# Start, feed-forward ends, final norm and stores of a streaming encoder step on eight cores: several orders changed at once

## The chip, the cores and the metric

The kernel runs on one Trainium2 chip, on all 8 of its cores. Every core runs the same program on its own share of the tokens, and the cores exchange nothing. The metric is the time of one execution in device microseconds (us), taken on the slowest core.

## The reference, cut to what matters

One inference step of a small hybrid model (width 1024, two layers) for a new stream of 512 tokens and 64 new tokens of a running stream. All arithmetic is float32.

```python
# layer 0: mLSTM + gated feed-forward with a causal convolution of width 3
proj = rmsnorm(x, g_norm) @ w_in            # q, k, v, output gate o, two gates per head
x = x + mlstm(proj) @ w_out
x = x + conv_ffn(x)                         # (gelu(conv(a)) * val) @ w_down, [a, val] = rmsnorm(x) @ w_up
kv = rmsnorm(x, g_kv_norm) @ w_kv           # shared keys and values
# layer 1: stick-breaking attention over cached and new keys + the same feed-forward
x = x + attention(rmsnorm(x, g) @ w_sb_q, [cache_k, k], [cache_v, v]) @ w_sb_o
x = x + conv_ffn(x)
y = rmsnorm(x, g_final)
```

## The kernel before

**Work of a core.** A core handles a window of 128 tokens at the end of a stretch of 512. It goes through "run A" (layer 0 and the shared keys) and "run B" (layer 1 and the output `y`). After both, each engine loads a flag from SBUF and branches (`both_paths`): if the short attention window was not enough, a long general path follows. With these inputs it is not taken, and the branch jumps over its code to the end of the program.

**Weights.** Weights come as blocks of 512 KB. SyncE (SP in the profile) issues their loads in the order of use into a ring of 13 slots, `wraw`; a load waits until the block 13 places earlier has been split or multiplied. For the keys, the values and the feed-forward, a block is split: ScalarE (ACT) copies it to a rounded high half `whi` (L1037), VectorE (DVE) subtracts to get the low half `wlo` (L1317), and TensorE (PE) multiplies three times (high by high, high by low, low by high) in the fp32r format. There are 4 slots for split blocks. All other products are plain float32 matmuls, which the trace records as two matmuls each.

**The start.** PE first runs `WARM = 9` dummy float32 matmuls (L1010). SP issues `gain`, then the first pair of rows of tiles of x (`xraw`, 512 KB), the first key block in two halves, and then pairs of x and key blocks in turn. For each of the 8 tiles `m` of x, ACT writes the high half `xhl` (L1121) and also squares the tile (L1130), with weight copies in between; DVE writes the low half (L1443), and adds the squares one after another into `rstd_t` (L1438). Before the fourth key block, PE multiplies that sum with a matrix of 1/1024 (L786) to get the mean squares, from which ACT and DVE make the roots.

**The feed-forward.** It goes over 11 groups `g`. For a group PE computes `U` (four split up blocks, L695 to L697), ACT scales it to `tok` (L1098), PE transposes it (L705), DVE runs the convolution (L1385 to L1397), ACT the gelu (L1088), DVE multiplies to `hid` (L1407), and ACT and DVE split that to `hb` (L1105, L1415). The down products of a group come two groups later: an even block `f` is split (L718 to L720), an odd one is plain (L716), and each has two column halves `c`, which add up in two PSUM banks, `y[0]` and `y[1]`. The last four down blocks, 18 to 21, are run for `c = 0` first and then for `c = 1`; the last two of them need `hid` of the last group. In run B, x itself is added into the `y` banks by 8 matmuls with the identity (`x_added`, L1002), which `begin()` runs behind the first up block. In run A, ACT copies `y` to `ytok` (L1209), PE transposes it back (`y_turned`, L751), and DVE adds it to x (L1614).

**The end.** For each half of `y` ACT takes the squares with their sum (L1287), and DVE multiplies the half by the final gain (L1712). Then follow the mean (L1716), Ln and Exp on ACT (L1289, L1290), a refining step on DVE (L1721, L1722), and two scalings by the root on DVE (L1726). SP stores one half (L591) and ACT the other (L1292); SP waits for both stores and only then reaches the branch (L536).

**Loads by GpSimd (POOL).** The cache tiles `kc` and `vc` are loaded behind the output projection of run A, with the store of the state `c` behind them (L1775, L1776, L1779); `gfin`, the final gain, behind the output projection of run B (L1804).

## Time and profile before

| | us |
|---|---|
| time, median of 3 runs (lowest to highest) | 437.32 (436.86 to 437.38) |
| the profiled execution's own time | 439.3 |
| its span on the slowest core, core 3 (all cores: 433.3 to 437.5) | 437.5 |
| busy in that span: PE / DVE / ACT / POOL | 412.5 / 271.8 / 231.7 / 13.1 |

The span reaches from the first to the last instruction of a core. The profiled execution took 1.8 us more than its longest span and 2.0 us more than the median of the runs. Times in rows are us from the start of the core's span; "idle before" is how long the engine had stood idle before a row, with what released it.

### The profile page before, as it was taken

How to read it: one execution, taken by the hardware profiler on the slowest of the kernel's cores; microseconds unless marked ns; L12 is line 12 of the kernel's file. 1: busy time of each engine (PE TensorE's matmuls, PEld its weight loads, DVE VectorE, ACT ScalarE, POOL GpSimd, SP SyncE). 2: the span in 40 equal slices, each digit the busy share in tenths (PEclk: the TensorE clock that was granted, in tenths of full speed). 3: DMA queues.
4: the chain of work that ended last, by engine and by line, in shares of the span. 5: the costliest groups of instructions: out<-in, count | busy, mean ns of one | idle time of the engine just before them, and what ended most of it. 6: DMA issues, size and time to landing. Idle time of an engine off the chain costs nothing.

```text
span 437.5 us, 5937 instructions; the slowest of 8 cores (433.3 to 437.5 us)
## 1 busy us (share of the span) xinstructions
PE 412.5 (94%) x2147; PEld 327.1 (75%) x2147; DVE 271.8 (62%) x518; ACT 231.7 (53%) x382; POOL 13.1 (3%) x32
## 2 busy tenths in 40 slices
PE   3999999999999989999999899999999999999980
PEld 3776878899989767777766699767987677677750
DVE  4935656014366799999897211044748998999842
ACT  2925435030545876676774360054558767667731
POOL 3200010000000100000000000000000000000000
PEclk9999999999999999999999999999999999999996
DMA  7999457043668999999999999975899999999701
GB/s 189 305 311 305 147 133 241 14 131 121 194 190 260 264 315 335 336 305 337 342 328 309 335 322 347 283 266 191 228 233 290 337 314 335 323 342 313 267 7 53
DMA packets 32340, 111.49 MB, mean 255 GB/s; under 512 B 3848, under 2 KB 5144, under 8 KB 32304
## 3 DMA queue, kind: packets, MB, share of 16 engines
q1 hardware_dynamic: 30560, 105.98, 76.0%
q0 software_dynamic: 1600, 4.79, 3.8%
q8 instruction: 19, 0.31, 0.3%
q10 hardware_dynamic: 144, 0.26, 0.2%
q14 instruction: 17, 0.14, 0.1%
HBM read 109.14 MB, written 1.89 MB: 254 GB/s over the span
## 4 chain that ended last, share of the span: by engine, by line
PE 81%; DVE 6%; DMA 5%; ACT 4%; issue 2%; SPq 0%; ACTq 0%; DVEq 0%
PE banks L653 16%; PE banks L716 7%; PE banks L695 7%; PE banks L697 7%; PE banks L696 7%; PE banks L770 5%; PE banks L771 5%; PE banks L772 5%; DMA wraw<-in_down 3%; PE banks L678 3%; ACT whi L1037 2%; PE banks L718 2%; PE banks L705 2%; PE banks L720 2%; PE banks L719 2%
## 5 line engine op out<-in xcount | busy, mean ns | idle before, releaser
L1317 DVE TENSOR_TENSOR wlo<-wraw,whi 128x1024 fp32r<-128x1024 f32 x121 | 144.8, 1221 | 19.1 <-ACT whi L1037 15.8
L1037 ACT ACTIVATE whi<-wraw 128x1024 fp32r<-128x1024 f32 x121 | 126.5, 1052 | 42.0 <-PE banks L697 39.3
L695 PE MATMUL banks<-whi,xf 128*128 128x512 f32 x176 | 77.0, 438 | 0.4 <-DVE wlo L1317 0.4
L697 PE MATMUL banks<-whi,xf 128*128 128x512 f32 x176 | 69.8, 396 | 0.0
L696 PE MATMUL banks<-wlo,xf 128*128 128x512 f32 x176 | 69.8, 396 | 0.0
L770 PE MATMUL banks<-whi,xhl 128*128 128x512 f32 x96 | 39.8, 415 | 5.5 <-DVE wlo L1329 5.5
L695 PEld LDWEIGHTS banks<-whi,xf 128*128 128x128 f32 x176 | 33.2, 188 | 11.9 <-issue 5.1
L716 PE MATMUL banks<-wraw,hid 128*128 128x512 f32 x88 | 42.0, 593 | 0.0
L696 PEld LDWEIGHTS banks<-wlo,xf 128*128 128x128 f32 x176 | 33.2, 189 | 10.7 <-issue 3.8
L697 PEld LDWEIGHTS banks<-whi,xf 128*128 128x128 f32 x176 | 33.1, 188 | 8.1
L771 PE MATMUL banks<-wlo,xhl 128*128 128x512 f32 x96 | 39.0, 406 | 0.0
L772 PE MATMUL banks<-whi,xhl 128*128 128x512 f32 x96 | 38.8, 404 | 0.0
L653 PE MATMUL banks<-xn,wraw 128*128 128x128 f32 x256 | 29.2, 275 | 0.0
L653 PEld LDWEIGHTS banks<-xn,wraw 128*128 128x128 f32 x256 | 29.1, 192 | 0.1
L770 PEld LDWEIGHTS banks<-whi,xhl 128*128 128x128 f32 x96 | 18.7, 195 | 10.6 <-issue 6.0
L718 PE MATMUL banks<-whi,hb 128*128 128x512 f32 x44 | 20.2, 459 | 3.8 <-DVE hb L1415 2.5
L771 PEld LDWEIGHTS banks<-wlo,xhl 128*128 128x128 f32 x96 | 18.7, 195 | 4.6 <-issue 0.2
L772 PEld LDWEIGHTS banks<-whi,xhl 128*128 128x128 f32 x96 | 18.7, 195 | 4.6
L716 PEld LDWEIGHTS banks<-wraw,hid 128*128 128x128 f32 x88 | 15.2, 190 | 9.2 <-issue 8.6
L1088 ACT ACTIVATE gel<-acc,par 128x128 f32<-128x128 f32 x44 | 15.0, 388 | 12.5 <-DVE acc L1397 12.5
L1098 ACT ACTIVATE tok<-banks,rstd 128x512 f32<-128x512 f32 x22 | 15.0, 683 | 5.5 <-PE banks L697 5.5
L720 PE MATMUL banks<-whi,hb 128*128 128x512 f32 x44 | 17.6, 400 | 0.0
(225 smaller groups left out, 538.5 us busy)
## 6 DMA issues: line engine op xcount, KB each, us to landing
wraw<-in_up SPq DMA_DIRECT2D x88, 512.0 KB, 10.3
wraw<-in_down SPq DMA_DIRECT2D x44, 512.0 KB, 12.6
wraw<-in_wv SPq DMA_DIRECT2D x8, 512.0 KB, 21.4
wraw<-in_wo SPq DMA_DIRECT2D x8, 512.0 KB, 5.3
wraw<-in_wout SPq DMA_DIRECT2D x8, 512.0 KB, 4.7
wraw<-in_wka SPq DMA_DIRECT2D x8, 512.0 KB, 16.6
wraw<-in_wqb SPq DMA_DIRECT2D x8, 512.0 KB, 9.6
wraw<-in_wva SPq DMA_DIRECT2D x8, 512.0 KB, 8.5
```

The source lines that it names most:

```text
L653: ins = mm(out, wraw[:, b % NRAW, k * P:(k + 1) * P], src[:, k0 + k, :], start=(first and k == 0), stop=(last and k == n - 1))
L695: mm(out, xf[:, i, 0, :], hi, start=(i == 0), stop=False)
L696: mm(out, xf[:, i, 0, :], lo, start=False, stop=False)
L697: ins = mm(out, xf[:, i, 1, :], hi, start=False, stop=(i == KT - 1))
L716: return mm(y[c], hid[:, g % 3, 1, :], wraw[:, b % NRAW, cols], start=False, stop=(f == FT - 1))
L718: mm(y[c], hb[:, g % 3, 0, :], hi, start=first, stop=False)
L720: return mm(y[c], hb[:, g % 3, 1, :], hi, start=False, stop=False)
L770: mm(outs[t], xhl[:, k, 0, toks], hi, start=(k == 0), stop=False)
L771: mm(outs[t], xhl[:, k, 0, toks], lo, start=False, stop=False)
L772: ins = mm(outs[t], xhl[:, k, 1, toks], hi, start=False, stop=(k == KT - 1))
L1037: a(whi[:, s % NSP, :], wraw[:, c % NRAW, :], ACT.Copy).then_inc(w_high, 1)
L1317: v.tensor_tensor(wlo[:, s % NSP, :], wraw[:, c % NRAW, :], fb(whi[:, s % NSP, :]), ALU.subtract).then_inc(w_split, 1)
```

## The change

1. At the start: ACT runs a small Copy before it waits for any load; the first tile of x has a load and a semaphore of its own (`x_first`), issued ahead of the first key half, and the second tile follows that half; the 8 squares on ACT and the 7 adds on DVE stand behind all high and low halves of x and the first four key blocks; `WARM` goes from 9 to 12.
2. Last down blocks: blocks 18 and 19 are run for both halves before 20 and 21 (in run A, block 19's second half comes behind the end of `y[0]`, ahead of the transposes).
3. `x_added` goes from the first group to the third (`g == LAG`, behind its second up block).
4. The final norm: ACT takes Ln straight from the second half's sum (the first half's, with 1/1024 and epsilon, is its bias); the refining step is folded; ACT scales the first half and DVE the second, straight from PSUM.
5. Both stores of `y` are issued by SP, behind its branch.
6. `kc`, `vc` and what stands behind them on POOL wait for the last convolution of run A's feed-forward; `gfin` waits for the ninth convolution of run B's.

```diff
-WARM = 9
+WARM = 12
@@ sync
-                    x_pair(0)
                     if r == 0:
+                        dma.dma_start(xraw[:, 0, :], A["x_now"][0, :, 0, :]).then_inc(x_first, 16)
                         dma.dma_start(wraw[:, 0, 0:512], A["wk"][0, :, 0:512]).then_inc(half_loaded, 16)
+                        dma.dma_start(xraw[:, 1, :], A["x_now"][0, :, 1, :]).then_inc(x_loaded[0], 16)
                         dma.dma_start(wraw[:, 0, 512:D], A["wk"][0, :, 512:D]).then_inc(w_loaded[0], 16)
...
                     load_blocks(r, 0, NB)
-
-                    dma.wait_ge(y_ready, 2 * B_NO[r] + 1)
-                    dma.dma_start(O["y"][:, 0:512], y2[:, 0:512]).then_inc(y_stored, 16)
-                    dma.wait_ge(y_stored, 32 * (B_NO[r] + 1))
...
             both_paths(dma, run)
+            for c in range(2):
+                dma.wait_ge(y_ready[c], 1)
+                dma.dma_start(O["y"][:, c * 512:(c + 1) * 512], y2[:, c * 512:(c + 1) * 512]).then_inc(y_stored, 16)
+            dma.wait_ge(y_stored, 32)
@@ tensor, ffn
                         if j == 0 and g == 0:
                             last_stats(r, k)
-                            if begin is not None:
-                                begin()
                         elif j == 0 and g <= LAG:
                             transposed(g - 1)
+                        elif j == 1 and g == LAG and begin is not None:
+                            begin()
...
-                for f in range(2 * LATE, FT):
+                last_two, turned = 2 * LATE + 2, begin is None
+                for f in range(2 * LATE, last_two):
+                    down(f, 0)
+                for f in range(2 * LATE, last_two - turned):
+                    down(f, 1).then_inc(w_used, 1)
+                for f in range(last_two, FT):
                     ins = down(f, 0)
                 ins.then_inc(out_full, 1)
-                for f in range(2 * LATE, FT):
+                if turned:
+                    down(last_two - 1, 1).then_inc(w_used, 1)
+                    y_turned(r, 0)
+                for f in range(last_two, FT):
                     down(f, 1).then_inc(out_full if f == FT - 1 else w_used, 1)
-                    if f == 2 * LATE and begin is None:
-                        y_turned(r, 0)
@@ scalar
+                split_until(s0 + 4)
+                for m in range(KT):
                     if m >= NSQ0:
                         act.wait_ge(sq0_used, (KT - 1) * n + max(m - NSQ0, 1))
...
                     a(sq0[:, m % NSQ0, :], xraw[:, m, :], ACT.Square).then_inc(sq0_ready, 1)
-                split_until(s0 + 4)
...
                 act.wait_ge(y_stat, n + 1)
-                own.link(a(yst[:, 3:4], yst[:, 2:3], ACT.Ln, bias=eps[:, 0:1]))
+                act.wait_ge(y_squared, 2 * n + 2)
+                own.link(a(yst[:, 3:4], yst[:, 1:2], ACT.Ln, scale=1.0 / D, bias=yst[:, 2:3]))
                 a(yst[:, 3:4], yst[:, 3:4], ACT.Exp, scale=-0.5).then_inc(y_raw, 1)
-                act.wait_ge(y_ready, 2 * n + 2)
-                act.dma_start(O["y"][:, 512:D], y2[:, 512:D]).then_inc(y_stored, 16)
+                act.wait_ge(y_root, n + 1)
+                a(y2[:, 0:512], xy[:, 0:512], ACT.Copy, scale=yst[:, 4:5]).then_inc(y_ready[0], 1)
...
+            act.wait_ge(warm_ready, 1)
+            a(nr[:, 0:1], neg_one[:, 0:1], ACT.Copy)
             act.wait_ge(gain_loaded, 16)
@@ vector
-                    if m > 1:
-                        add_squares(m - 1)
                 split_until(s0 + 4)
-                add_squares(KT - 1)
+                for m in range(1, KT):
+                    add_squares(m)
...
+                v.scalar_tensor_tensor(out=yst[:, 4:5], in0=yst[:, 6:7], scalar=1.5, in1=yst[:, 3:4], op0=ALU.add, op1=ALU.mult
+                                       ).then_inc(y_root, 1)
+                copied(dve, first)
+                dve.wait_ge(y_root, n + 1)
+                freed(v.scalar_tensor_tensor(out=y2[:, 512:D], in0=bank(second), scalar=yst[:, 4:5], in1=gfin[:, 512:D], op0=ALU.mult,
+                                             op1=ALU.mult), second)
+                copied(dve, second)
+                dve.sem_inc(y_ready[1], 1)
@@ gpsimd
+                pool.wait_ge(conv_ready, g_base(r) + FG)
                 pool.dma_start(kc[:, :, :], A["cache_k"][tile]).then_inc(cache_loaded, 16)
...
+                pool.wait_ge(conv_ready, g_base(r) + LATE)
                 pool.dma_start(gfin[:, :], A["g_final"].broadcast_to([P, D])).then_inc(gfin_loaded, 16)
```

## Rows read from the trace of the kernel before

**Rows 1.** The page: busy time of the engines; the costliest group, L1317.

```profile
PE 412.5 (94%) x2147; PEld 327.1 (75%) x2147; DVE 271.8 (62%) x518; ACT 231.7 (53%) x382; POOL 13.1 (3%) x32
...
L1317 DVE TENSOR_TENSOR wlo<-wraw,whi 128x1024 fp32r<-128x1024 f32 x121 | 144.8, 1221 | 19.1 <-ACT whi L1037 15.8
```

**Rows 2.** Timeline of core 3, start: start us, us, what [idle before <-releaser].

```profile
7.75 1.28 ACT L1121 ACT_TABLE_LOAD   x1 [7.75 <-DMA xraw<-in_x_now]
...
11.34 0.77 PE L770 MATMUL banks<-whi,xhl 128*128 128x512 f32 x1 [5.53 <-DVE wlo L1329]
...
16.60 0.63 PE L770 MATMUL banks<-whi,xhl 128*128 128x512 f32 x1
...
17.03 0.55 PE L771 MATMUL banks<-wlo,xhl 128*128 128x512 f32 x1
```

**Rows 3.** Windows of core 0, PE: stretch, us, busy (count), granted clock, DMA share, GB/s.

```profile
6.20:9.60 3.40, 0.00 (x0) 1.00 0.95 302
10.30:16.40 6.10, 6.10 (x15) 0.50 1.01 300
17.00:24.00 7.00, 7.00 (x32) 1.00 0.97 294
```

**Rows 4.** Line L786 on core 3, the matmuls on the summed squares.

```profile
L786 PE MATMUL banks<-rstd_t,mean_d x2: 590/590/591, 30.9 to 31.4; 128*128 128x512 f32 x2
```

**Rows 5.** Line L552, only the load of the fourth key block (issued at 6.2).

```profile
DMA to landing us min/median/max: 13.7/13.7/13.7
```

**Rows 6.** Timeline of core 3, DVE: two dependent operations of 512 columns.

```profile
33.38 0.69 DVE L1348 TENSOR_TENSOR rstd_t<-nr 128x512 f32<-128x512 f32 x1 [7.98 <-ACT nr L1063]
34.11 0.69 DVE L1349 SCALAR_TENSOR_TENSOR rstd_t<-banks,rstd_t 128x512 f32<-128x512 f32 x1
```

**Rows 7.** Timeline of core 3, end of run A's feed-forward.

```profile
235.89 1.06 ACT L1037 ACTIVATE whi<-wraw 128x1024 fp32r<-128x1024 f32 x1 [1.93 <-DMA wraw<-in_down]
...
237.58 0.66 PE L705 MATMUL banks<-ident,tok 128*128 128x128 f32 x4 [0.95 <-ACT tok L1098]
...
242.76 0.47 PE L718 MATMUL banks<-whi,hb 128*128 128x512 f32 x1 [1.24 <-DVE hb L1415]
...
244.59 0.60 ACT L1209 ACTIVATE ytok<-banks 128x512 f32<-128x512 f32 x1 [2.31 <-PE banks L716]
```

**Rows 8.** Timeline of core 3, first groups of run B's feed-forward.

```profile
321.49 2.03 PE L1002 MATMUL banks<-ident,x 128*128 128x128 f32 x16
...
341.52 0.50 PE L718 MATMUL banks<-whi,hb 128*128 128x512 f32 x1 [0.67 <-DVE wlo L1317]
...
343.59 0.66 PE L705 MATMUL banks<-ident,tok 128*128 128x128 f32 x4 [0.40 <-ACT tok L1098]
```

**Rows 9.** Timeline of core 3, the end of the program.

```profile
422.32 0.48 PE L718 MATMUL banks<-whi,hb 128*128 128x512 f32 x1 [1.24 <-DVE hb L1415]
...
427.26 0.60 ACT L1287 ACTIVATE ysq<-banks 128x512 f32<-128x512 f32 x1 [2.42 <-PE banks L716]
...
429.51 1.00 DVE L1726 TENSOR_SCALAR y<-xy,yst 128x512 f32<-128x512 f32 x2
```

**Rows 10.** Lines L536 (the flag's load ahead of the branch) and L326 (behind it).

```profile
L536 DVEq TENSOR_LOAD <-flag x1: 541/541/541, 429.5 to 429.5; - x1
...
L536 SPq TENSOR_LOAD <-flag x1: 467/467/467, 434.0 to 434.0; - x1
...
L326 DVEq DRAIN  x1: 27/27/27, 433.4 to 433.4; - x1
...
L326 SPq DRAIN  x1: 23/23/23, 437.2 to 437.2; - x1
```

**Rows 11.** DMA issues by line: KB each, us to landing; only the load of `kc`.

```profile
kc<-in_cache_k POOLq DMA_DIRECT2D x1, 512.0 KB, 9.6
```

**Rows 12.** Line L926 on core 3, attention's first products.

```profile
L926 PE MATMUL banks<-qb,kc x16: 219/275/275, 286.3 to 288.8; 128*128 128x64 f32 x16
```

**Rows 13.** Windows of core 3, PE, behind run A's feed-forward (columns as in rows 3).

```profile
240.00:290.00 50.00, 48.76 (x350) 1.00 1.00 323
```

48 lines of the change are left out of this document (26 added, 22 removed).

## The prediction

> **What bounds the kernel now.** I first read the busy times on the page: PE is busy 412.5 of 437.5 us [rows 1]. So a gain has to come from PE's 25 us of idle time, from matmuls that run slower than they could, or from what lies ahead of PE's first and behind its last matmul. I then went through PE's pauses in the timeline. About 5.5 us lie between the dummy matmuls and the first product [rows 2]. In the middle, pauses of 0.4 to 1.2 us stand at the starts and ends of the two feed-forwards [rows 7, 8]. From 427.26, when ACT takes up the last half of y, PE has nothing left, and the span goes on for 10.2 us [rows 9]. Elsewhere PE runs without a gap, so a stage between these places ends earlier by just as much as PE enters it earlier, if its data are there. The change touches all of these places, so I price each by itself. The sum is made against the profiled execution on core 3, which took 439.3 us with a span of 437.5; the runs' median lies 2.0 lower, at 437.32, and I take the same difference off at the end.
>
> **1. The start.** When the first pair of x lands, ACT loads a table (1.28 us), and the first product comes at 11.34, 3.6 us after the landing [rows 2]. The small Copy takes the table load out of that path: -1.3. The other part is the order of loads. Before, 768 KB had to land for the first product (a pair of x and half a key block), now 512 KB. At the 302 GB/s of this stretch [rows 3] 256 KB are 0.85 us, but ACT also reaches the weight half sooner by one tile copy. I take -1.9 in all, so 9.4 on core 3; the bounds are -1.3 (the table alone) and -2.3.
>
> Next is the clock. On core 3 neighbouring products start 0.43 us apart at 16.6 to 17.03 [rows 2]: 512 columns in 0.43 us is the 1.2 GHz level. On core 0 the record shows it directly. The granted clock was 1.00 while PE stood idle from 6.2 to 9.6 behind its dummies, then 0.50 over 15 matmuls in 6.1 us, then 1.00 with 32 matmuls in 7.0 us [rows 3], so 0.41 against 0.22 us. From 11.34 to about 17.4 core 3 ran 14 products at the low level, at about 0.20 extra each: 2.8 us. The change adds 3 dummies, 6 records of 128 float32 columns; 16 records of that form took 2.03 us at the high level [rows 8], so these take about 0.2 each at the low one, or 1.3 in all. The dummies ended at 11.34 - 5.53 = 5.8 and now end at 7.1; the first product comes at 9.4, so PE idles 2.3 us in place of 5.5. I take it that most cores then enter at the high level. The high level fell in core 0's idle time; whether it outlasts a shorter pause no row shows. So the ends are: all of the 2.8, and nothing.
>
> The Trainium skill speaks against counting on this: its page "TensorE: Matmul & The Clock Gate" (Part 1, What's actually happening) says that the point at which the clock rises is not tied to the kernel's start, so that one kernel shows a different number of slow matmuls from run to run. By that rule the 2.8 us would be luck of a run and the sum would go without them; that the rise came at different times on different cores is what the trace agrees with.
>
> But the start isn't limited by PE alone now, since the squares moved. Before, the sums were ready well ahead of the matmul on them (L786) at 30.9 [rows 4]. PE's way from its first product to L786 is three key blocks of 24 products. It took 19.6 us for these 72 (11.34 to 30.9), of which 2.8 were the low clock's, so it needs 16.8 without them, so PE would be there at 9.4 + 16.8 = 26.2. The sums now wait for the fourth key block. It was issued at 6.2 and landed 13.7 later, at 19.9 [rows 5]; then come ACT's copy (1.0, [rows 7]), DVE's low half (1.2, [rows 1]) and seven adds, each of which waits for the one before. Two dependent DVE operations of that size start 0.73 apart [rows 6], so 5.1: 19.9 + 1.0 + 1.2 + 5.1 = 27.2 (26.5 if the block lands 0.7 earlier, as a smaller queue ahead allows). Thus the adds, hidden before, are the last to end, and they take back 1 us of what clock and loads give. L786 comes at 27.1 in place of 30.9: -3.8 us. The bounds are 26.2 (-4.7) and, with the clock low for 14 products, 29.2 (-1.7). Since the slowest of eight cores sets the time, I add +0.9, as one of them will likely still meet the low level for a while. Start: **-2.9**.
>
> **2. Run A's feed-forward, the load.** At 235.89 ACT got a down block that it had waited 1.93 us for; its copy of U stood behind it in the queue, and PE paused 0.95 us [rows 7]. `kc` and `vc` (1 MB, with a smaller store behind them) no longer run among this stage's loads. At 323 GB/s [rows 13] the two loads alone are 3.2 us of transfer, more than the 1.93 needed: **-0.95**, bounds 0 and -0.95.
>
> What these loads now meet is the stretch from 240 to 290, whose DMA share is 1.00 while PE is busy 48.76 of 50 [rows 13]. The ring is 13 blocks deep and PE waited for no block there, so I cost it at 0; if the lead were gone, up to 3.2 us would show, or 3.9 with the store. In POOL's queue the stores of c, m and k stand behind the moved wait, and none of them is awaited before the end. Attention needs the caches at 286.3 [rows 12] and `kc` took 9.6 us to land [rows 11], so some 36 us are spare. `gfin`, half as large as the two together, goes out behind the ninth convolution, two groups or some 18 us ahead of the end, and DVE needs it only for y.
>
> **3. The last down blocks.** Both feed-forwards pause 1.24 us for `hb` of the last group, at 242.76 and 422.32 [rows 7, 9]. From 422.32 PE runs three pair-halves (20 and 21; 18 and 19; 20 and 21) in 4.94 us, so a pair-half is 1.6. In run B one pair-half moves into the pause, fills it and overruns it by 0.2: **-1.4**. In run A only block 18's second half (0.7) moves there, and block 19's covers `ytok` after it (ACT's 0.60 at 244.59, rows 7); but the second half's chain through ACT then comes closer to PE. I take **-0.5**, bounds 0 and -1.1.
>
> **4. x_added.** Its 16 records (2.03 us, [rows 8]) leave the first group and come in the third, just ahead of the two pauses there, 0.67 (DVE's low half late) and 0.40 (ACT's copy of U late) [rows 8]. ACT's and DVE's work up to there hangs on PE's progress and so comes 1.7 earlier, while PE's own arrival at these points stays: **-1.1**, bounds 0 and -1.1.
>
> **5. The end.** SP's store wait ended at 434.0, when it loaded the flag; the branch let it go at 437.2 [rows 10]. So 3.2 us of branch stood behind the stores. SP now does it some 25 us earlier, while it waits for y. Who is next? DVE loads the flag at 429.5 and is through at 433.4, 3.9 later [rows 10]; now it first waits for its last product. That product comes sooner: the two scalings that took 1.00 in a row [rows 9] run side by side, and one hand-over goes. I estimate the last half ready 2.6 us behind the last square's start, in place of 3.25 (429.51 + 1.00 - 427.26). Then DVE: 2.6 + 3.9 + 0.2 = 6.7 us from that square to the end. SP: its second store goes out at about 2.8, and before the stores were in 3.5 us behind the last half (434.0 - 430.5): 6.3. So DVE's branch is last, at 6.7 against 10.2: **-3.5**, bounds -3.0 and -3.9.
>
> The Trainium skill's page "Advanced Engine Details and Errata" (Control Flow Timing) gives a compare-and-branch some 108 ns. By it little would be had here, about 0.6 us with the flag's load, and the sum would be 2.6 us smaller. The trace disagrees: 3.2 us on SP from the load to the next instruction [rows 10], and the trace decides.
>
> **Sum.** -2.9 - 0.95 - 1.4 - 0.5 - 1.1 - 3.5 = -10.35. 439.3 - 10.35 = 428.95, and 2.0 off for the median gives **427.0 us**.
>
> **Rivals.**
> (a) The clock stays low at the start of the slowest core, as the last 5.5 us of idle time had it: L786 at 29.2 in place of 27.1 + 0.9, so +1.2: 428.2 us. For it: it fell on core 0 while PE idled [rows 3]. Against: the pause is now about 2.3. Chance 0.17.
> (b) The branch's price isn't hidden: if SP must fetch its last instructions again behind the branch, or the stores land later from one queue, only the 0.5 of the shorter chain stays: 430.0 us. Against: SP has 25 us for it. Chance 0.10.
> (c) The loads moved behind run A's feed-forward lengthen a stretch whose DMA share is 1.00 already [rows 13]: up to 3.9 us come back as waits for blocks: 430.9 us. Chance 0.06.
> (d) The other side: the cache loads starve. They run from POOL's queue against SP's stream at share 1.00, and attention waits for both at 286 [rows 12], some 4 us earlier now. They cost nothing up to 42 us after their issue at 240. From 57 us on (286 + 10.35 - 240, with the whole gain eaten), the kernel is slower than 437.3. `kc` took 9.6 with the same stream beside them [rows 11], so the chance is 0.03; at 60 us it would give 441.
> (e) The parts do what they say but one hidden wait takes all of it back, within 0.2%: 0.02, 437.3 us.
> The forecast holds 0.62.
>
> **Range and chances.** The forecast's own range is 425.4 to 428.2. To hold 8 in 10 it is widened to 424.8 (L786 at 26.2 and no core at the low level: 427.0 - 0.9 - 0.9, and 0.4 from the end's bound, rounded) and up to 430.2, past (a) and (b). A run of this kernel can tell about 0.2% (0.9 us) from no change. Faster by more than that: (a), (b), (c) and the forecast, 0.95. Within: 0.02. Slower: 0.03.
>
> **What would show each step.** L770's first row on core 3 at 9.4, and its neighbours 0.23 apart; L786 at 26.5 to 27.5, released by DVE's adds (L1438's new line), with a PE pause of up to 1 us ahead of it. No wait of ACT for `in_down` near 230, and a pause ahead of L718 of about 0.5 in run A and none in run B. No pause over 0.1 at L718 and L705 in the third group of run B. SP's TENSOR_LOAD near 400, and DVE's DRAIN the last of the engines', 6.5 us behind the last L1287. The prediction is wrong if L786 is held past 28, if waits for `wraw` appear after 240, or if the end stays longer than 7.5 us.

## The result and the profile after

The changed kernel takes **430.5 us** (429.81 to 430.75, 4 runs), the one before 437.24 beside it (436.86 to 437.38). The ratio is 0.985, with an interval of 0.9835 to 0.9863. So it is faster, by 1.5%, but less than forecast: 427.0 was predicted, and 430.5 lies just above the range that ended at 430.2. Some executions of every kernel here ran at a lowered clock and took clearly longer; they are left out of all numbers, and as only one execution of the kernel before is left beside after_again, warm16, warm20 and cache_old, these have no ratio.

The profiled execution took 430.75 us, with a span of 428.9 on its slowest core, core 7. The other cores took 426.0 to 427.6. Time less span is 1.8 us, as before (439.3 and 437.5). So like compares with like: the span of the slowest core fell by 8.6 us, where the sum said 10.35.

The page's busy times, and the weight's low half (L1340 now, L1317 before), to be held against [rows 1]:

```profile
PE 412.2 (96%) x2153; PEld 327.7 (76%) x2153; DVE 271.6 (63%) x517; ACT 233.2 (54%) x384; POOL 13.1 (3%) x32
...
L1340 DVE TENSOR_TENSOR wlo<-wraw,whi 128x1024 fp32r<-128x1024 f32 x121 | 144.7, 1221 | 19.4 <-ACT whi L1053 16.1
```

PE's work is the same to 0.3 us. All that was gained is idle time and time outside PE's work, as the forecast argued.

**Start.** Timeline of core 7: its first product (L786 now, L770 before), against [rows 2].

```profile
9.66 0.76 PE L786 MATMUL banks<-whi,xhl 128*128 128x512 f32 x1 [3.40 <-DVE wlo L1352]
```

Windows of core 7, PE (stretch, us, busy, granted clock, DMA share, GB/s), against [rows 3]:

```profile
6.30:9.60 3.30, 0.00 (x0) 0.86 1.00 358
9.70:15.40 5.70, 5.70 (x14) 0.50 1.03 316
15.50:24.00 8.50, 8.50 (x38) 1.00 0.97 312
```

The matmul on the summed squares on core 7 (L802 now, L786 before), against [rows 4]:

```profile
L802 PE MATMUL banks<-rstd_t,mean_d x2: 591/592/592, 29.2 to 29.6; 128*128 128x512 f32 x2
```

The slowest core is one that did what the forecast hoped most cores would not. PE stood idle for 3.4 us behind its dummies, the clock fell, and 14 matmuls ran at the 1.2 GHz level. Its mean-square matmul is at 29.18, and not at 27.1. Core 0, which had the high level throughout, shows the other half of the story in its waits from 0 to 31 us (us in total, times, longest):

```profile
PE banks L786 <- DVE wlo L1352: 1.6, 1, 1.6
...
PE banks L786 <- DVE wlo L1340: 1.3, 1, 1.3
...
PE banks L802 <- DVE rstd_t L1461: 0.3, 1, 0.3
```

The first is the wait for the first product (at 8.51). The second is new: PE now reaches the second key block before its low half is ready. ACT, which copies the block first, waits for the block's load itself (timeline of core 0):

```profile
13.29 1.06 ACT L1053 ACTIVATE whi<-wraw 128x1024 fp32r<-128x1024 f32 x1 [0.90 <-DMA wraw<-in_wk]
```

The third is the wait for the squares' adds. Core 0 needs 18.9 us from its first product to L802 (27.45) and has lost nothing to the clock.

**Middle.** Timeline of core 7: end of run A's feed-forward, the third group of run B, and the end of run B; against [rows 7], [rows 8] and the first line of [rows 9].

```profile
239.84 0.47 PE L728 MATMUL banks<-whi,hb 128*128 128x512 f32 x1 [0.54 <-DVE hb L1438]
...
328.77 0.47 PE L705 MATMUL banks<-whi,xf 128*128 128x512 f32 x1 [0.21 <-DVE wlo L1340]
...
330.75 0.66 PE L715 MATMUL banks<-ident,tok 128*128 128x128 f32 x4 [0.34 <-ACT tok L1114]
...
411.36 1.06 ACT L1053 ACTIVATE whi<-wraw 128x1024 fp32r<-128x1024 f32 x1 [1.96 <-DMA wraw<-in_down]
...
412.33 0.67 ACT L1114 ACTIVATE tok<-banks,rstd 128x512 f32<-128x512 f32 x1
...
413.05 0.66 PE L715 MATMUL banks<-ident,tok 128*128 128x128 f32 x4 [0.72 <-ACT tok L1114]
...
418.24 0.54 PE L728 MATMUL banks<-whi,hb 128*128 128x512 f32 x1
```

Run A's pause for `hb` is 0.54 in place of 1.24, run B's is gone, and so are the 0.67 and 0.40 of [rows 8]. The 0.21 and 0.34 near 329 and 331 were there before the change too (334.0 and 336.0 on core 3). Run A's feed-forward, where `x_added` has no part, still has the two pauses that run B lost (core 7):

```profile
159.09 0.50 PE L728 MATMUL banks<-whi,hb 128*128 128x512 f32 x1 [0.68 <-DVE wlo L1340]
...
161.15 0.66 PE L715 MATMUL banks<-ident,tok 128*128 128x128 f32 x4 [0.39 <-ACT tok L1114]
```

But at 411.36 stands a wait that the kernel before has on no core of its profile here: ACT waits 1.96 us for a down block, with its copy of U behind it in the queue, and PE pauses 0.72 at the transposes. It is the picture of [rows 7], one feed-forward later.

**End.** Timeline of core 7, against [rows 9]:

```profile
421.69 0.60 ACT L1307 ACTIVATE ysq<-banks 128x512 f32<-128x512 f32 x1 [0.86 <-PE banks L726]
...
423.62 0.72 ACT L1313 ACTIVATE y<-xy,yst 128x512 f32<-128x512 f32 x1 [0.61 <-DVE yst L1741]
423.69 0.75 DVE L1745 SCALAR_TENSOR_TENSOR y<-banks,yst,gfin 128x512 f32<-128x512 f32 x1
424.36 0.90 SPq L603 DMA_DIRECT2D out_y<-y  x2
```

The flag's load ahead of the branch (L539) and the last drain behind it (L327) on core 7, against [rows 10]:

```profile
L539 SPq TENSOR_LOAD <-flag x1: 464/464/464, 398.4 to 398.4; - x1
...
L539 DVEq TENSOR_LOAD <-flag x1: 542/542/542, 424.6 to 424.6; - x1
...
L327 SPq DRAIN  x1: 7/7/7, 427.6 to 427.6; - x1
L327 DVEq DRAIN  x1: 27/27/27, 428.7 to 428.7; - x1
```

SP takes its branch near 399, and its last drain comes at 427.6, when the stores are in. DVE's branch ends last, at 428.7; so it is on seven of the eight cores, and on core 1 SP's drain comes 0.2 us behind DVE's. From the last square's start to the end of the span it is 7.2 us; it was 10.2.

### The profile page after: what moved, and what is told of

It reads as the page before. It is cut to its first block, busy times and chain, and to the rows that moved or that the text cites. A ratio compares the mean times of both kernels' runs of the same rounds, so it can differ in the third digit from the quotient of the medians.

```text
span 428.9 us, 5956 instructions; the slowest of 8 cores (426.0 to 428.9 us)
## 1 busy us (share of the span) xinstructions
PE 412.2 (96%) x2153; PEld 327.7 (76%) x2153; DVE 271.6 (63%) x517; ACT 233.2 (54%) x384; POOL 13.1 (3%) x32
## 4 chain that ended last, share of the span: by engine, by line
PE 85%; DMA 5%; DVE 4%; ACT 3%; issue 1%; SPq 0%; ACTq 0%; DVEq 0%
PE banks L663 17%; PE banks L726 8%; PE banks L705 7%; PE banks L707 7%; PE banks L706 7%; PE banks L786 6%; PE banks L787 5%; PE banks L788 5%; DMA wraw<-in_down 3%; PE banks L688 3%; PE banks L728 2%; PE banks L730 2%; PE banks L715 2%; PE banks L729 2%; ACT whi L1053 2%; PE banks L901 2%
## 5 line engine op out<-in xcount | busy, mean ns | idle before, releaser
L1340 DVE TENSOR_TENSOR wlo<-wraw,whi 128x1024 fp32r<-128x1024 f32 x121 | 144.7, 1221 | 19.4 <-ACT whi L1053 16.1
L786 PE MATMUL banks<-whi,xhl 128*128 128x512 f32 x96 | 39.8, 414 | 3.4 <-DVE wlo L1352 3.4
L663 PE MATMUL banks<-xn,wraw 128*128 128x128 f32 x256 | 29.2, 275 | 0.0
L786 PEld LDWEIGHTS banks<-whi,xhl 128*128 128x128 f32 x96 | 18.6, 194 | 8.4 <-issue 3.8
L787 PEld LDWEIGHTS banks<-wlo,xhl 128*128 128x128 f32 x96 | 18.7, 195 | 4.7 <-issue 0.2
L788 PEld LDWEIGHTS banks<-whi,xhl 128*128 128x128 f32 x96 | 18.6, 194 | 4.7
L730 PE MATMUL banks<-whi,hb 128*128 128x512 f32 x44 | 17.6, 399 | 0.0
## 6 DMA issues: line engine op xcount, KB each, us to landing
wraw<-in_down SPq DMA_DIRECT2D x44, 512.0 KB, 10.3
```

What stands on the lines that cost most here:

```text
L663: ins = mm(out, wraw[:, b % NRAW, k * P:(k + 1) * P], src[:, k0 + k, :], start=(first and k == 0), stop=(last and k == n - 1))
L730: return mm(y[c], hb[:, g % 3, 1, :], hi, start=False, stop=False)
L786: mm(outs[t], xhl[:, k, 0, toks], hi, start=(k == 0), stop=False)
L787: mm(outs[t], xhl[:, k, 0, toks], lo, start=False, stop=False)
L788: ins = mm(outs[t], xhl[:, k, 1, toks], hi, start=False, stop=(k == KT - 1))
L1340: v.tensor_tensor(wlo[:, s % NSP, :], wraw[:, c % NRAW, :], fb(whi[:, s % NSP, :]), ALU.subtract).then_inc(w_split, 1)
```

## The experiments

Eight cores give eight spans in each run, and their mean varies less than the time, which is the slowest one's. So each run is told by its ratio or its times and by the mean core's span. For the profiled execution of each kernel I also cut the span in four at the same instructions: the first key product, the mean-square matmul, the start of the last square of y, and the end. "Slowest" is the core with the longest span.

| kernel | time, us | mean core's span | first product, mean | to mean-square | to last square | to end | slowest: mean-square, to last square |
|---|---|---|---|---|---|---|---|
| before | 439.3 | 435.7 | 10.4 | 19.0 | 396.35 | 9.9 | 30.9, 396.3 |
| before_again | 437.55 | 434.5 | 10.0 | 19.0 | 395.7 | 9.9 | 30.1, 395.8 |
| before_warm16 | 438.71 | 435.2 | 10.4 | 18.0 | 396.85 | 9.9 | 29.6, 397.6 |
| after | 430.75 | 427.0 | 8.4 | 19.2 | 392.2 | 7.2 | 29.2, 392.5 |
| after_again | 430.19 | 427.05 | 8.3 | 19.2 | 392.3 | 7.3 | 27.4, 393.7 |
| after_ref | 431.06 | 427.4 | 9.0 | 18.4 | 392.8 | 7.2 | 27.9, 394.1 |
| gfin_old | 430.12 | 426.7 | 8.9 | 19.0 | 391.65 | 7.2 | 29.4, 391.6 |
| gfin_later | 430.31 | 427.1 | 9.0 | 19.2 | 391.7 | 7.25 | 29.6, 391.6 |
| squares_old | 430.02 | 426.9 | 9.0 | 18.7 | 391.95 | 7.2 | 29.4, 391.6 |
| warm16 | 431.0 | 426.55 | 9.3 | 18.0 | 392.0 | 7.2 | 28.3, 393.7 |
| warm20 | 429.94 | 426.9 | 9.1 | 18.5 | 392.2 | 7.2 | 28.1, 392.7 |
| ms_later | 430.59 | 427.0 | 9.5 | 19.6 | 390.8 | 7.2 | 31.0, 390.55 |
| cache_old | 430.41 | 427.4 | 8.7 | 18.9 | 392.5 | 7.25 | 27.8, 393.6 |
| order_old | 433.36 | 430.8 | 9.0 | 18.8 | 395.8 | 7.25 | 28.2, 396.0 |
| tail_sp_old | 432.85 | 428.9 | 9.3 | 18.6 | 391.7 | 9.3 | 29.5, 391.7 |
| comb16 | 429.26 | 425.6 | 8.8 | 19.3 | 390.2 | 7.2 | 29.9, 390.2 |
| comb20 | 429.44 | 425.4 | 9.2 | 18.7 | 390.2 | 7.25 | 30.2, 390.2 |
| comb16_sq | 428.87 | 425.5 | 9.0 | 17.6 | 391.6 | 7.25 | 28.2, 391.6 |

In ms_later, comb16 and comb20 the mean-square matmul stands six products (1.4 us) later, so 1.4 goes from the column before it to the one behind. The first product's mean lies between 8.3 and 9.5 in the ten profiles with 12 dummies, with the same instructions ahead of it, so a difference in that column of one profile says little. The chips differ too: the mean core's span of the kernel before was 434.8 us on two of them and 436.1 on a third.

after_again and after_ref are the changed kernel once more, on the chips of the runs that they are compared with. For after_again it had been expected that the slowest core is one whose clock rose, fell in the pause and rose again near 15.5, with its mean-square matmul at 28.9 to 29.3. Core 3, the slowest, did meet the low level, but only up to 12.1, and was at that matmul by 27.4; it lost its time later, as the experiment with gfin's load shows.

**The kernel before, once more.** The edit: none.

> The kernel before the change once more, for a second profile of it. Theory 1, the profiled execution (439.3 us) had a slow start on core 3 alone, and a profiled execution carries no surcharge of its own: here the time is 436.9 to 437.7, time less the slowest span is again 1.8 us, and the slowest core's mean-square matmul comes 1 to 2 us ahead of 30.9. Rival, a profiled execution takes 2 us more than others: 439.3 again, with the mean-square matmul still at about 31 on the slowest core.

Measured: 437.55 us, slowest span 435.7, its mean-square matmul at 30.1. That is less than the median of the same kernel's 11 other executions on that chip (438.39), so profiling adds no 2 us of its own. The slowest core of the first profile was 1.8 us longer in span than the slowest here: 0.9 was there by the mean-square matmul, 0.5 came on the way to the last square and 0.4 behind it. The expected theory had a slow start on core 3 alone, but the mean core was 1.1 us longer as well. Whether that was bad luck of one execution or a slower chip isn't shown.

**gfin's load at its old place, and later.**

```diff
-                pool.wait_ge(conv_ready, g_base(r) + LATE)        # gfin_old
-                pool.wait_ge(conv_ready, g_base(r) + LATE)
+                pool.wait_ge(conv_ready, g_base(r) + LATE + 1)    # gfin_later
```

> The changed kernel with gfin's load issued where it was before the change (behind attention's output products, some 50 us earlier). Theory 1, the moved load takes DMA time from the last down blocks of run B: ACT's wait for in_down near 409 us (2.0 us on core 7, 0.8 to 1.8 on the others) and PE's pause at the transposes of U behind it (0.2 to 0.7) go, and the time falls by 0.4 to 0.8 us, to 429.7 to 430.1. Rival, the blocks are late because run B now gets to them earlier against the same stream: the wait stays at 1 us or more, and the time stays within 0.2 us of 430.5. Third: the load costs the same somewhere earlier in the feed-forward, and a wait for blocks shows there.

> The changed kernel with gfin's load behind the tenth convolution in place of the ninth, some 9 us later, when the last down blocks have mostly landed. Theory 1, the cost of the moved load is its overlap with the last down blocks: ACT's wait for in_down near 409 (0.6 to 3.1 us) is gone or under 0.5 on every core, gfin lands by 418 and is not waited for, PE's pauses at the transposes of U stay under 0.5, and the way from the mean-square matmul to the last square is 392.2 to 392.4 on all cores in place of 392.2 to 394.2. Time 429.5 to 430.0. Rival: it is now late for y, DVE waits for it, and the tail grows by 1 us or more.

Measured: gfin_old 0.980 of the kernel before (0.978 to 0.982), gfin_later 0.980 (0.977 to 0.982). ACT's wait near 409 is gone, and the way from the mean-square matmul to the last square is 391.6 to 391.7 on every core of gfin_old and on all but one of gfin_later, where the changed kernel has 391.7 to 394.1 in its three profiles. Core 3 of after_again had the longest of these waits in its profile (after_ref has one of 3.42); core 7 of gfin_later shows the same place with the load moved on. Timelines, first of after_again:

```profile
410.82 1.06 ACT L1053 ACTIVATE whi<-wraw 128x1024 fp32r<-128x1024 f32 x1 [3.11 <-DMA wraw<-in_down]
411.79 0.67 ACT L1114 ACTIVATE tok<-banks,rstd 128x512 f32<-128x512 f32 x1
412.51 0.66 PE L715 MATMUL banks<-ident,tok 128*128 128x128 f32 x4 [1.87 <-ACT tok L1114]
```

and of gfin_later:

```profile
410.11 1.06 ACT L1053 ACTIVATE whi<-wraw 128x1024 fp32r<-128x1024 f32 x1 [0.21 <-PE banks L707]
411.52 0.69 ACT L1114 ACTIVATE tok<-banks,rstd 128x512 f32<-128x512 f32 x1 [0.35 <-PE banks L707]
412.67 0.60 PE L715 MATMUL banks<-ident,tok 128*128 128x128 f32 x4
```

So the moved load is the cause, through its overlap with the last down blocks: 0.5 to 1.1 us on the mean core in the three profiles of the changed kernel (392.2 to 392.8 against 391.7), and up to 2.5 on one. It isn't paid every time: tail_sp_old has the load moved too, and its mean core took 391.7. Nine microseconds later the load costs nothing and is still in time for y. In the time of the whole kernel it shows as well: gfin_old has 430.0 us and squares_old, on the same chip and with the load moved, 430.8; gfin_later has 430.5 and ms_later, on its chip and with the load moved, 432.0. The intervals of the ratios overlap, so the size (some 1 us) isn't sharp.

**The squares back among the copies of x.** ACT's eight squares and DVE's adds are issued as before the change, and the copies and loads as changed.

```diff
@@ scalar
                         split_until(s0 + SPLIT_AT.index(m) + 1)
-                split_until(s0 + 4)
-                for m in range(KT):
                     if m >= NSQ0:
...
                     a(sq0[:, m % NSQ0, :], xraw[:, m, :], ACT.Square).then_inc(sq0_ready, 1)
+                split_until(s0 + 4)
@@ vector
+                    if m > 1:
+                        add_squares(m - 1)
                 split_until(s0 + 4)
-                for m in range(1, KT):
-                    add_squares(m)
+                add_squares(KT - 1)
```

> The changed kernel with ACT's squares and DVE's adds back among the copies of x, nothing else undone. Theory 1, as the forecast had it: the adds behind the fourth key block hold the mean-square matmul by some 0.7 us, and with the squares early this wait goes; but ACT then reaches the second key block some 4 to 5 us later (8 squares of 0.6), and PE's wait for that block's low half (0.2 to 1.8 us now) grows to 3 or more. So the time rises by 1.5 to 3.5 us, to 432 to 434. Rival, the wait for the second block is one for its transfer, not for ACT: then it stays as it is, the wait for the adds goes, and the time falls by up to 0.7 us to 429.8.

Measured: 0.983 of the kernel before (0.9806 to 0.9855); the mean core's span over the runs is 427.1, and that of the changed kernel 426.8, 427.1 and 427.3 in three sets. The waits are those of the rival: the one for the adds is gone, the one for the second key block is as it was (1.3 us on core 5), so it is one for the block's load and not for ACT. But the time doesn't fall (430.8 us). The squares' new place gives no gain that shows here.

**More dummies.** 16 and 20 in place of 12, and 16 in place of 9 in the kernel before.

```diff
-WARM = 12
+WARM = 16      # warm16; warm20: 20
```

> The changed kernel with 16 dummy matmuls in place of 12 (8 records more, 1.0 to 1.7 us). Theory 1, the pause behind the dummies on the slowest core (3.4 to 3.6 us) brings the low clock and so some 2 us: now it is about 2.3, one core in eight or fewer meets it, and the time falls by 0.5 to 1.5 us. Rival, the rise of the clock is not tied to the pause: as many cores as with 12 (2 to 4 of 8) meet the low level, the time is unchanged within 0.2%.

> The changed kernel with 20 dummy matmuls (16 records more than now, 2.0 to 3.3 us, so they end at 8.1 to 9.3 us). Theory 1: no core has a pause over 1.5 us behind them, none meets the low level, and every core's mean-square matmul comes at 26.5 to 28; the cores whose data come early (7.6) lose up to 1.5 us, but they are not the slowest. Time 428.5 to 429.5. Rival, the dummies are now the bound on all cores and the low clock was no loss: 430.5 to 431.5.

> The kernel before the change with 16 dummy matmuls in place of 9, nothing else changed: what the clock alone is worth at its start. Theory 1, the forecast's price: at most two cores meet the low level behind the dummies where six or seven of eight did, each of them saves 2 to 2.8 us, the way from the first product to the mean-square matmul falls from 18.8 us to 16.8 (a wait for the adds can't hold it here, they are early), and the kernel is 1.5 to 2.5 us faster, 435.5. Rival, the low level hid waits for the second key block: PE gets to that block earlier and waits for it, the way stays at 18 to 18.8, and the time falls by 0 to 0.8 us.

Measured, on the changed kernel: against after_again on the same chip (mean core's span over its runs 427.1, slowest core's 428.8) warm16 has 426.65 and 428.2, warm20 426.75 and 427.95. All eight cores ran products at the low level in both profiles of the kernel before with 9 dummies (by the distance of the matmuls where the record of the clock starts later), three to six of eight in the ten profiles of the changed kernel with 12, one of eight in each of three with 16, none and one in two with 20 (some of these are from the last set below). So the dummies do what they are for; it is worth 0.4 us on the mean core and 0.6 to 0.85 on the slowest. The medians are 429.9 and 429.8 against 430.3. For warm20 that is less than theory 1 asked, though no core met the low level and every mean-square matmul came at 26.5 to 28.2: seven of its eight cores now wait 0.8 to 1.35 us for the adds instead.

On the kernel before: 0.9989 (0.9976 to 1.0001), so nearly nothing in time, and 0.95 off the mean core's span (435.1 against 436.1). The row that matters is core 5 of that profile, which had the high level from its first product on. Windows of core 5, and its mean-square matmul:

```profile
10.10:15.00 4.90, 4.90 (x21) 1.00 0.98 299
15.00:26.50 11.50, 11.50 (x51) 1.00 1.01 307
```

```profile
L786 PE MATMUL banks<-rstd_t,mean_d x2: 591/592/592, 26.9 to 27.4; 128*128 128x512 f32 x2
```

From 10.05 to 26.93 is 16.9 us, with no pause. So PE's own need is what the forecast said, and the data of the kernel before allow it, for a PE that comes at 10. Six of the eight cores still met the low level there. Core 0 did so for 8 matmuls:

```profile
11.20:14.50 3.30, 3.30 (x8) 0.50 0.99 313
```

These six needed 18.4 us, so a short low stretch costs 1.5; core 7 of the changed kernel, with 14 matmuls at the low level, needed 19.5, so a long one costs 2.6. The mean way fell by 1.0, and the slowest core of that run was one of the six. The time came as the rival had it, but not for its reason: no core waited for the second key block, and six met the low level. The length of the pause behind the dummies doesn't decide that alone: it was 2.0 to 3.8 us on these six, and 3.0 and 3.1 on the two that were spared.

**The mean-square matmul six products later.**

```diff
                 for g in range(4):
-                    if g == 3:
...
-                        mm(out, mean_d[:, :], rstd_t[:, :], start=True, stop=True).then_inc(out_full, 1)
-                    token_block(b0 + OFF_K + g, outs, g, g == 3, lambda k: pe.wait_ge(x_split, KT * n + k + 1))
+                    token_block(b0 + OFF_K + g, outs, g, g == 3, lambda k: pe.wait_ge(x_split, KT * n + k + 1),
+                                among=mean_square if g == 3 else None)
```

(`among` is called behind the second token tile of the block's first row of weights.)

> The changed kernel with the mean-square matmul six products later, in the fourth key block, so that the last add of squares has 1.4 us more. Theory 1, the adds hold PE on most cores (0.2 to 0.7 us ahead of that matmul, 1.2 on one): the wait is gone on all cores, nothing else is late for it (the roots' transposes had 1.5 us to spare), and the mean core's span falls by 0.3 to 0.5 us; the slowest core, where the wait was 0 to 0.7, gains 0 to 0.5. Rival, the wait only moves on, to the fourth key block's weights or to the transposes of the roots: no change within 0.1 us.

Measured: 0.983 (0.981 to 0.985); mean core 427.0 in the profile and 427.5 over the runs. Where the clock was high the wait is gone: core 5 needs 18.3 from 8.7 to 27.0, which is 16.9 and the six products. But six of eight cores met the low level in this run and needed 1.4 us or more beyond that. Alone, the edit buys nothing that its ratio shows (the changed kernel has 0.985 and 0.9835).

**The cache loads at their old place.**

```diff
-                pool.wait_ge(conv_ready, g_base(r) + FG)
                 pool.dma_start(kc[:, :, :], A["cache_k"][tile]).then_inc(cache_loaded, 16)
```

> The changed kernel with the loads of kc and vc issued where they were before the change (among the transfers of run A's feed-forward). Theory 1, as the forecast had it: ACT's wait of 1.9 us for a down block near 230 and PE's pause of 0.95 at the transposes of U come back: 0.95 slower, 431.4. Rival 1: with PE 2 us earlier into this stretch than in the kernel before, the stream of blocks is behind by more, and it costs 1.5 to 3: 432 to 433.5. Rival 2: the moved loads cost as much where they are now, and nothing changes.

Measured: mean core's span over its runs 427.4 against 427.1 for after_again on the same chip, slowest core 429.05 against 428.8. That is no more than three sets of the changed kernel differ among themselves (426.8 to 427.3). On two of eight cores the pause of [rows 7] is back; core 5 is one (timeline):

```profile
232.97 1.06 ACT L1053 ACTIVATE whi<-wraw 128x1024 fp32r<-128x1024 f32 x1 [2.06 <-DMA wraw<-in_down]
234.66 0.66 PE L715 MATMUL banks<-ident,tok 128*128 128x128 f32 x4 [1.18 <-ACT tok L1114]
```

On the other six PE doesn't pause there. So in the changed kernel the moved loads are worth some 0.25 us, which is hardly clear of nothing, and not 0.95. Rival 1 fell; nothing came back on most cores. The pause isn't steady in the kernel before either: it stands on seven of eight cores in the first profile and on four in before_again, there with 0.4 to 0.8 us. Why it is mostly gone in the changed kernel without the moved loads isn't settled. The new order of the down blocks gives a weight buffer back earlier, but the two were not undone together.

**The old order of the last down blocks.** Both feed-forwards run their last four down blocks as before the change.

```diff
-                for f in range(2 * LATE, last_two):
-                    down(f, 0)
-                for f in range(2 * LATE, last_two - turned):
-                    down(f, 1).then_inc(w_used, 1)
-                for f in range(last_two, FT):
+                for f in range(2 * LATE, FT):
                     ins = down(f, 0)
                 ins.then_inc(out_full, 1)
...
+                for f in range(2 * LATE, FT):
                     down(f, 1).then_inc(out_full if f == FT - 1 else w_used, 1)
+                    if f == 2 * LATE and begin is None:
+                        y_turned(r, 0)
```

> The changed kernel with the last down blocks of both feed-forwards in the order of before. Theory 1: PE's pause of 1.24 us for hb comes back in run B and grows from 0.5 to 1.24 in run A, so the way from the mean-square matmul to the last square grows by 1.9 to 2.1 us on every core: 432.3 to 432.6. Rival, part of the gain was already had from the data coming earlier: 0.5 to 1.0 us, 431.0 to 431.5.

Measured: 0.988 (0.986 to 0.990). The mean core's span over its runs is 430.7, against 427.5 for ms_later on the same chip, which differs from the changed kernel only at the start: 3.1 us. (This chip was the slowest for the kernel before, 436.1 against 434.8 on two others, so here the spans of one chip are compared and not the ratios.) That is more than both theories. Timeline of core 0, end of run B:

```profile
409.96 1.06 ACT L1046 ACTIVATE whi<-wraw 128x1024 fp32r<-128x1024 f32 x1 [1.85 <-DMA wraw<-in_down]
...
412.43 1.06 ACT L1046 ACTIVATE whi<-wraw 128x1024 fp32r<-128x1024 f32 x1 [1.40 <-DMA wraw<-in_down]
...
414.11 0.66 PE L714 MATMUL banks<-ident,tok 128*128 128x128 f32 x4 [2.12 <-ACT tok L1107]
...
419.29 0.47 PE L727 MATMUL banks<-whi,hb 128*128 128x512 f32 x1 [1.25 <-DVE hb L1431]
```

The two pauses for `hb` are back in full (1.25 here, 1.2 in run A against 0.54), which is the 1.9 to 2.1 expected. The rest stands at the transposes, where PE pauses 2.1 us for a late down block (1.1 to 2.9 on the eight cores, against 0 to 2.2 in the changed kernel). The kernel before has this order and no such pause, with gfin loaded early; so it is most likely gfin's load again, but the two were not undone together. The old order costs more in the changed kernel than its own pauses, so the parts of the change don't add up one by one.

**SP's stores ahead of its branch.**

```diff
                     load_blocks(r, 0, NB)
+                    for c in range(2):
+                        dma.wait_ge(y_ready[c], B_NO[r] + 1)
+                        dma.dma_start(O["y"][:, c * 512:(c + 1) * 512], y2[:, c * 512:(c + 1) * 512]).then_inc(y_stored, 16)
+                    dma.wait_ge(y_stored, 32 * (B_NO[r] + 1))
             both_paths(dma, run)
-            for c in range(2):
-                dma.wait_ge(y_ready[c], 1)
...
-            dma.wait_ge(y_stored, 32)
```

> The changed kernel with SyncE's two stores of y and the wait for them back ahead of its branch, all else as changed. Theory 1, the branch costs SyncE 3.2 us behind the stores: the last half is ready 2.6 us behind the last square's start, the stores are in 3.3 later, then 3.2 of branch and 0.2: 9.3 us from that square to the end of the span in place of 7.2, so the time rises by 2.1 us to 432.6. Rival, the branch on the other engines ends last anyhow: under 0.5 us more, 430.5 to 431.0.

Measured: 0.987 (0.985 to 0.989). The stretch from the last square to the end is 9.3 us on the mean core in place of 7.2: +2.1, as expected. Line L327 of core 0, whose span was 431.0:

```profile
L327 DVEq DRAIN  x1: 61/61/61, 428.1 to 428.1; - x1
L327 SPq DRAIN  x1: 58/58/58, 430.8 to 430.8; - x1
```

SP ends last again, 2.7 us behind DVE, and the rest of the end's gain (9.9 to 9.3) is the shorter chain.

**The limits taken away together.**

> The changed kernel as it is, beside the three that combine the single edits. Ratio to the kernel before 0.980 to 0.985; slowest core's first product at 9.5 to 10, mean-square matmul at 28 to 29.3.

> The changed kernel with 16 dummies, the mean-square matmul six products later and gfin's load at its old place. Theory 1, three limits stood side by side at the start and at the end, and each hid the others' removal: with all gone the way from the first product to the mean-square matmul is 16.7 us (18.1 with the six products ahead of it) on nearly every core, the body behind it 392.3 less 1.4, and the slowest core ends 1.5 to 2.3 us earlier than in the changed kernel: time 428.2 to 428.9 where that has 430.4. Rival, the second key block's transfer is the bound (PE waited up to 1.8 us for it): the way stays at 19 or more with those six products, and the time is 429.5 to 430.

> The same with 20 dummies. Theory 1: no core meets the low level, but the dummies end at 8.1 to 9.3 and delay the cores with early data; the slowest core has late data and does not care: within 0.3 us of the one with 16. Rival: the dummies' end is the first product's time on all cores, 0.5 to 1 us slower than with 16.

> The changed kernel with 16 dummies, gfin's load at its old place and the squares and adds back among the copies of x (the mean-square matmul in its place). Theory 1, ACT has time for the squares there, as the adds' wait is gone and the second key block comes no later: within 0.3 us of comb16. Rival, the eight squares (0.6 us each) delay ACT's copies of the key blocks now that PE no longer loses time to the low clock: PE waits 1 to 2 us more for the low halves of the blocks, and the kernel is 1 to 2 us slower than comb16.

Measured, all on one chip, as ratio to the kernel before, and mean and slowest core's span over the runs: after_ref 0.9835 (0.982 to 0.985), 427.3, 429.0; comb16 0.980 (0.979 to 0.9815), 425.6, 427.4; comb20 0.979 (0.978 to 0.981), 425.5, 427.2; **comb16_sq 0.979 (0.978 to 0.981), 425.7, 427.1**. Median times are 431.0, 429.3, 429.2 and 429.1. So each is 1.7 to 1.9 us faster than the changed kernel, and all three are equal. For comb16 theory 1 had 428.2 to 428.9; it came 0.4 later, as four of its cores still wait for the second key block. In after_ref the slowest core's mean-square matmul, at 27.9, came just ahead of the span named for it.

On the mean core the three give 1.7 to 1.9 us over the runs, and the table says where. From the mean-square matmul to the last square it is 391.6 (1.4 added back for comb16 and comb20), as in gfin_old: that part, 0.6 to 1.2 against the profiles of the changed kernel, gfin's load gives alone. The start is another matter. With 12 dummies the mean core is at that matmul by 27.4 to 27.6, and by 27.6 or 27.7 with the adds out of the way (ms_later less 1.4, squares_old); with 16 or 20 dummies alone by 27.3 and 27.5; with both by 26.6 to 26.7. So at the start either cure gives 0.2 at most, and the two together some 0.8: the low clock and the wait for the adds hid each other. (These are single profiles, but the three with both cures agree to 0.1, though their first product comes no earlier.)

Core 3 of comb16_sq, timeline and L802, shows a start without any loss:

```profile
8.85 0.47 PE L786 MATMUL banks<-whi,xhl 128*128 128x512 f32 x1 [1.69 <-DVE wlo L1351]
```

```profile
L802 PE MATMUL banks<-rstd_t,mean_d x2: 590/590/591, 25.7 to 26.2; 128*128 128x512 f32 x2
```

From 8.85 to 25.7 it is 16.9 us again. On 11 of the 24 cores PE still waits for the second key block, up to 1.3 us (core 4 of comb16, whose first product is at 7.5). The slowest core, with its first product at 9.8 to 10.4, is in all three the one that still meets the low level. That comb16_sq equals comb16 says that the squares needn't have moved at all: the rival there (1 to 2 us for PE's waits) fell.

## Why the prediction was wrong

Its direction held and so did most of its mechanisms, but one difference was taken off that doesn't carry over, gfin's load and a wait for the second key block were missing from the sum, and two terms, the low clock's and the end's, were mis-sized. Against the profiled execution's own time it was 1.8 us too low (428.95 against 430.75); the rest of the 3.5 is its last step.

**The last step: "and 2.0 off for the median".** This is the largest error. The difference between the profile (439.3) and the runs' median (437.32) was treated as something that every profile adds. It isn't: before_again came at 437.55. The terms for the start and the end lead from core 3's 30.9 and 10.2 to times worked out without its lateness, so they had already taken away 0.9 and 0.4 of it, and these were taken off twice. The rest doesn't carry over to another kernel's profile either. The measured median of the changed kernel is only 0.25 below its own profile. 1.8 + 2.0 - 0.25 is the 3.5.

**1. The start, forecast -2.9.** Two of its steps held, and one in part. The first product came 2.0 earlier on the mean core of this profile (10.4 to 8.4; forecast 1.9), but over the ten profiles with 12 dummies it comes at 8.9, and at 10.3 over the three of the kernel before, so 1.4 is the fairer number. PE's own need of 16.8 was right to 0.1 (16.9), as before_warm16 and comb16_sq show. And a core that had the high clock throughout has its mean-square matmul at 26.7 to 27.5, held by the adds for 0.3 to 0.7; the forecast put it at 27.1. The step that failed is the allowance of 0.9 "as one of them will likely still meet the low level": the slowest of eight met it in nine of the ten profiles with 12 dummies, and in six of them for 12 to 14 matmuls, so that its mean-square matmul came at 29.2 to 29.6 (ms_later less 1.4), about the bound that rival (a) used. In the first profile that is 1.2 us more than forecast. On the cores with the high clock a wait is missing from the sum: PE comes so early now that the second key block isn't ready. On the mean core the way from first product to mean-square matmul hardly shortened (19.0 to 18.4 or 19.2 in the three profiles), because that wait and the adds took what the clock gave.

Against rival (a) it was held that the pause would be 2.3 us. It was 3.4 on core 7, since its dummies ended at 6.3 and its first product came at 9.66. The Trainium skill's page "TensorE: Matmul & The Clock Gate" (Part 1, What's actually happening) had warned that the number of slow matmuls differs from run to run; the trace agrees, with three to six cores of eight in ten profiles of 12 dummies. But it isn't luck alone, as the counts for 16 and 20 dummies show.

**2. Run A's load, forecast -0.95.** The wait and the pause are gone, but the moved loads don't deserve it all: putting them back costs some 0.25. The loads cost nothing where they are now, as forecast; rivals (c) and (d) fell. **What failed is gfin**, in the same part: it was costed at nothing, because "DVE needs it only for y". That looked at who waits for the load and not at what it runs beside. It costs 0.7 on core 7 of this profile, and in two later ones it made the slowest core the slowest (393.7 and 394.1 to the last square).

**3. The last down blocks, forecast -1.4 and -0.5.** Measured by the pauses: -1.24 and -0.7. Together right to 0.1. Undone alone in the changed kernel, though, the order is worth 3.1.

**4. x_added, forecast -1.1.** The pauses of 0.67 and 0.40 are gone, while run A's first groups, which weren't changed, keep theirs; so right. No run undid this part alone. (The prediction had PE run without a gap elsewhere; pauses of 0.44 and 0.36 near 125, in both kernels, are not in its list, but they change no term.)

**5. The end, forecast -3.5.** It is -3.0 on the slowest core (10.2 to 7.2) and -2.7 on the mean one. The mechanism is right and rival (b) wrong: SP's branch is hidden, and DVE's ends last. The missing 0.5: DVE loads the flag 2.9 behind the last square (forecast 2.6), and needs 4.1 from there to its drain (3.9 by [rows 10]).

In sum, on the slowest core: +1.2 (start), +0.7 (gfin), +0.5 (end), and -0.6, by which the rest of the body did better than forecast (396.3 to 392.5, and 0.7 of gfin's within it: -4.5 against -3.95). That makes the 1.8. Of the 0.6, 0.5 is how a pause is counted. PE's records overlap, so the idle time shown before one is less than what PE lost. The product ahead of the pause of 0.67 in [rows 8] is this:

```profile
340.46 0.39 PE L697 MATMUL banks<-whi,xf 128*128 128x512 f32 x1
```

From its start to the next one's, at 341.52, it is 1.06 us where neighbours start 0.23 apart: 0.83 lost, 0.16 more than shown. The other pauses of [rows 7, 8, 9] come out the same way. Four such pauses went and one came, so 3 times 0.16. What remains is 0.1.

## What to carry to other kernels

Before a term is taken from the slowest core of one profile, see how far that core's start is luck; take either the term or the difference to the median, never both. On eight cores the time is the maximum, so a loss that meets one core now and then counts nearly in full. Where two losses stand at the same place, a cure for one can show nothing until the other is cured too: here the low clock and the wait for the adds gave 0.2 us at most one by one, and some 0.8 together. A load that is moved has to be priced by the transfers it will run beside, not only by its reader.

## What the runs showed of the hardware

The clock can fall again later. Core 1 of the changed kernel paused 1.82 us for the second key block, and then this (windows, PE):

```profile
16.50:19.60 3.10, 3.10 (x9) 0.50 1.00 296
20.00:24.00 4.00, 4.00 (x18) 1.00 1.02 317
```

So a pause for data at the start can cost twice, once itself and once by some 1.5 us of slower matmuls behind it; that core's mean-square matmul came at 28.43, 0.8 behind the mean. Core 1 of cache_old, the slowest of its profile, paused 2.07 us for the adds, up to 27.8, and had the same:

```profile
28.20:31.40 3.20, 3.20 (x7) 0.50 0.99 328
```

The branch costs an engine microseconds, as [rows 10] had shown: in tail_sp_old SP's compare stands at 428.1 and its next instruction at 430.8. It isn't so on every engine: on core 7 of the changed kernel the next instruction comes 3.5 us behind the compare on DVE, 2.5 on ACT and 0.5 on POOL. Taken 25 us early it costs nothing at the end: in the changed kernel SP's drain comes 0.2 us behind the end of its wait for the stores.
